# A MoE layer kernel: a small slot table for the first eight blocks, and the bias products placed around it

**Profiler page.** How to read it: one execution, slowest core, us unless ns; L and a number is a source line. 1 busy time by engine, 2 the same in 40 slices (tenths; PEclk the granted TensorE clock), 3 DMA queues, 4 the chain that set the end, 5 groups by cost and what they waited for, 6 DMA issues and landing times.

```text
span 1557.2 us, 53881 instructions
## 1 busy us (share of the span) xinstructions
PE 1413.7 (91%) x22298; PEld 897.4 (58%) x22299; DVE 589.3 (38%) x1770; ACT 251.1 (16%) x730; POOL 326.6 (21%) x518
## 2 busy tenths in 40 slices
PE   4988999978968879999999999999999999998896
PEld 2554556644445546666666666666666666664553
DVE  1158896455473223333333333333333333322232
ACT  2133345432101001010101011111111111110000
POOL 1200000000022213232323232222322222221222
PEclk8999999988968989999999999999999999998998
DMA  9962110010358997979797999999999999999993
GB/s 367 316 241 109 55 55 1 1 67 15 132 230 314 413 418 277 414 270 413 274 406 275 411 396 413 400 405 409 398 410 413 413 416 413 413 413 415 416 411 125
DMA packets 88330, 473.09 MB, mean 304 GB/s; under 512 B 12324, under 2 KB 21768, under 8 KB 39144
## 3 DMA queue, kind: packets, MB, share of 16 engines
q1 hardware_dynamic: 72208, 451.86, 70.8%
q0 software_dynamic: 15664, 20.36, 5.8%
q10 hardware_dynamic: 424, 0.43, 0.1%
HBM read 460.02 MB, written 14.42 MB: 305 GB/s over the span
## 4 chain that ended last, share of the span: by engine, by line
PE 56%; DMA 17%; DVE 17%; ACT 4%; issue 3%; SPq 3%; DVEq 0%; POOL 0%; POOLq 0%; ACTq 0%
PE psum L1094 16%; PE psum L1072 14%; DMA W<-w_down 13%; PE psum L1054 7%; PE psum L796 6%; PE psum L860 3%; DMA W<-w_up 2%; SPq L335 2%; PE psum L1080 2%; DVE SMALL L1510 2%; DVE SMALL L1505 2%; DMA W<-w_in 2%; ACT SMALL L715 2%; DVE W L1182 1%; DVE SMALL L1508 1%
## 5 line engine op out<-in xcount | busy, mean ns | idle before, releaser
L1054 PE MATMUL psum<-W,SMALL 128*32 128x128 f32 x9984 | 338.2, 280 | 11.1 <-DMA W<-w_up 11.1
L1094 PE MATMUL psum<-W,SMALL 128*32 128x256 f32 x4992 | 312.5, 390 | 22.3 <-DMA W<-w_down 16.3
L1072 PE MATMUL psum<-W,SMALL 128*32 128x256 f32 x4992 | 287.4, 382 | 27.2 <-issue 25.2
L1054 PEld LDWEIGHTS psum<-W,SMALL 128*32 128x32 f32 x9984 | 279.6, 109 | 46.6 <-DMA W<-w_up 13.9
L1072 PEld LDWEIGHTS psum<-W,SMALL 128*32 128x32 f32 x4992 | 161.5, 111 | 145.1 <-issue 43.7
L1094 PEld LDWEIGHTS psum<-W,SMALL 128*32 128x32 f32 x4992 | 147.0, 111 | 136.3 <-DMA W<-w_down 23.4
L1505 DVE TENSOR_TENSOR SMALL<-psum,biasT 128x256 f32<-128x256 f32 x78 | 33.1, 425 | 455.1 <-PE psum L1080 455.1
L796 PE MATMUL psum<-W 128*128 128x512 f32 (+1 forms) x384 | 167.8, 571 | 2.6 <-DMA W<-w_in 2.6
L493 POOL DMA_INDIRECT out<-SMALL,gidx x78 | 124.5, 1596 | 75.2 <-POOL SMALL L490 68.0
L711 ACT ACTIVATE SMALL<-psum 128x256 f32<-128x256 f32 x78 | 30.0, 384 | 669.1 <-PE psum L1072 669.1
L478 POOL COPY SMALL<-SMALL 128x256 f32<-128x256 f32 x78 | 31.2, 400 | 442.4 <-PE psum L1028 442.4
(11 more groups left out here) (258 smaller groups left out, 1240.7 us busy)
## 6 DMA issues: line engine op xcount, KB each, us to landing
W<-w_up SPq DMA_DIRECT2D x128, 1024.0 KB, 27.4
W<-w_gate SPq DMA_DIRECT2D x128, 1024.0 KB, 20.9
W<-w_down SPq DMA_DIRECT2D x128, 1024.0 KB, 29.2
W<-w_ada SPq DMA_DIRECT2D x12, 2048.0 KB, 13.9
W<-w_in SPq DMA_DIRECT2D x5, 2048.0 KB, 7.6
W<-w_out SPq DMA_DIRECT2D x1, 4096.0 KB, 13.2
W<-x SPq DMA_DIRECT2D x4, 512.0 KB, 15.7
W<-x SPq DMA_DIRECT2D x1, 2048.0 KB, 7.8
```

What stands on the lines that cost most here:

```text
L1054: ins = pe.matmul(bank[2 + hf][BS * q:BS * q + BS, 0:P], xT[:, k % 2, k // 2, :], w, start=(k == 0), stop=(k == KT - 1))
L1072: ins = pe.matmul(bank[0][BS * q:BS * q + BS, 0:DQ], xT[:, k % 2, k // 2, :], GATE[s][:, k, DQ * q:DQ * q + DQ], start=(k == 0), stop=(k = ...
L1094: ins = pe.matmul(bank[6][BS * q:BS * q + BS, 0:DQ], aT[:, 4 * hf + i, :], DOWN[s][:, k, DQ * q:DQ * q + DQ], start=(k == 0), stop=(k == K ...
```

**Old kernel.**

- time, median of 3 runs: 1559.34 us (1556.43 to 1561.86)
- the profiled execution's own time: 1559.16 us
- its span in the profile: 1557.2 us
- TensorE matmul busy: 1413.7 us (91%)
- VectorE busy: 589.3 us (38%)
- GpSimd busy: 326.6 us (21%)
- moved by DMA: 473.09 MB, mean 304 GB/s
- by kind in the chain that ended last: PE 56%, DMA 17%, DVE 17%

**Computes.**

```python
top_vals, top_idx = lax.top_k(logits, TOP_K)          # 4 of 32
gates = jax.nn.softmax(top_vals, axis=-1)
...
def expert_block(args):
    xb, e = args
    g = jnp.minimum(xb @ w_gate[e] + b_gate[e], SWIGLU_LIMIT)
    u = jnp.clip(xb @ w_up[e] + b_up[e], -SWIGLU_LIMIT, SWIGLU_LIMIT)
    a = g * jax.nn.sigmoid(SWIGLU_ALPHA * g) * (u + 1.0)
    return a @ w_down[e] + b_down[e]
...
contrib = ybuf[dest].astype(jnp.float32) * g_s[:, None]
y = jax.ops.segment_sum(contrib, tok_s, num_segments=T)
x = x + g2 * y
```

**Modification.** Between the slot positions and the full one-hot matrices VectorE now builds a one-hot matrix of 8 columns (RH0), with all of LH right behind it. TensorE multiplies the two into a table of 8 columns, and VectorE decodes it into the indices of the first eight blocks. GpSimd takes the first gather from these, ahead of its second multiplication of token columns; the first three gathers read only columns of the small table. Its store of the first tile of x2 comes behind the third gather instead of behind the first. The bias products stand as 3 before the small table, 2 between the small and the full tables, and 3 behind the transposes of the first block's rows (before: 4 ahead of the tables and 4 behind them). VectorE now scales the first block's rows before it decodes the full tables, and adds the last three bias products after both. The transposes of the gate matrix come one step earlier, and the first block waits for all bias additions before it reuses a PSUM bank.

```diff
@@ GpSimd
-            for hf in range(2):
+            def token_cols(hf):
                 js = slice(8 * hf, 8 * hf + 8)
                 pool.wait_ge(sem("raw_ready"), hf + 1)
                 pool.tensor_tensor(RH[:, js, MAXB:2 * MAXB], RAW[:, js],
                                    tokm[:, js].unsqueeze(2).to_broadcast([P, 8, MAXB]), ALU.mult) \
                     .then_inc(sem("token_cols"), 1)
 
-            pool.wait_ge(sem("cum_ready"), 1)
-            pool.wait_ge(sem("tabi_ready"), 1)
+            token_cols(0)
+            pool.wait_ge(sem("tabi_first"), 1)
             pool.wait_ge(sem("xhat_stored"), 16 * NT)
...
             pool.tensor_copy(gidx[:, 0:1], tabi[:, 0:1]).then_inc(sem("gidx_ready"), 1)
             pool.wait_ge(sem("gidx_ready"), 1)
             gather()
-
-            pool.wait_ge(sem("start_ready"), 1)
-            pool.dma_start(acc_dram[0:Q * P, :].rearrange("(p h) d -> p (h d)", h=Q), x2[:, 0, :]) \
-                .then_inc(sem("scattered"), 16)
+            token_cols(1)
+            pool.wait_ge(sem("cum_ready"), 1)
...
             for n in (1, 2):
...
                 gather()
+            pool.wait_ge(sem("start_ready"), 1)
+            pool.dma_start(acc_dram[0:Q * P, :].rearrange("(p h) d -> p (h d)", h=Q), x2[:, 0, :]) \
+                .then_inc(sem("scattered"), 16)
             pool.wait_ge(sem("start_stored"), 16 * (NT - 1))
+            pool.wait_ge(sem("tabi_ready"), 1)
@@ TensorE (the gate matrix's transposes now stand ahead of the order_mats product)
             pe.wait_ge(sem("routing_dve"), ROUTED["biasT_done"])
-            for n in range(4):
+            for n in range(3):
                 bias(n)
-
+            pe.wait_ge(sem("routing_dve"), ROUTED["first_cols"])
+            for j in range(16):
+                if j % 8 == 0:
+                    pe.wait_ge(sem("slots_ready"), j // 8 + 1)
+                ins = pe.matmul(bank[2][:, 0:FEW], LH[:, j, :], RH0[:, j, :], start=(j == 0), stop=(j == 15))
+            ins.then_inc(sem("routing_pe"), 1)
+            for n in range(3, 5):
+                bias(n)
             for j in range(16):
                 if j % 8 == 0:
                     pe.wait_ge(sem("onehot_ready"), j // 8 + 1)
                     pe.wait_ge(sem("token_cols"), j // 8 + 1)
                 ins = pe.matmul(bank[1][:, 0:2 * MAXB], LH[:, j, :], RH[:, j, :], start=(j == 0), stop=(j == 15))
             ins.then_inc(sem("routing_pe"), 1)
-            for n in range(4, 2 * NT):
-                bias(n)
...
             rows_in()
+            for n in range(5, 2 * NT):
+                bias(n)
...
                         pe.wait_ge(sem("gsb_ready"), b1)
+                        pe.wait_ge(sem("bias_added"), 2 * NT)
@@ VectorE
+            link(tt(RAW0, CT[:, C_BLOCK:C_BLOCK + FEW].unsqueeze(1).to_broadcast(w3),
+                    bpos.unsqueeze(2).to_broadcast(w3), ALU.is_equal))
+            tt(RH0, RAW0, tokm.unsqueeze(2).to_broadcast(w3), ALU.mult).then_inc(sem("routing_dve"), 1)
             for hf in range(2):
                 js = slice(8 * hf, 8 * hf + 8)
...
+                tt(LH[:, js], iota.unsqueeze(1).to_broadcast(g3(P)), spos[:, js].unsqueeze(2).to_broadcast(g3(P)),
+                   ALU.is_equal).then_inc(sem("slots_ready"), 1)
+
+            dve.wait_ge(sem("xhat_stored"), 16 * NT)
+
+            def onehot(hf):
...
+            onehot(0)
+            dve.wait_ge(sem("routing_pe"), ROUTED["first_done"])
+            link(ts(tf[:, 0:FEW], bank[2][:, 0:FEW], float(Q), qbase, ALU.mult, ALU.add))
+            link(ts(tf2[:, 0:FEW], tf[:, 0:FEW], float(Q * T - 1), None, ALU.min))
+            own(dve.tensor_copy(tabi[:, 0:FEW], tf2[:, 0:FEW]), "tabi_first", 1)
+            onehot(1)
...
-            for n in range(4):
+            for n in range(5):
                 add_bias(n)
...
+            dve.wait_ge(sem("xg_used"), 1)
+            scale_shift(1)
 
             dve.wait_ge(sem("routing_pe"), ROUTED["tables_done"])
...
-            dve.tensor_copy(tabi[:, 0:MAXB], tf2).then_inc(sem("tabi_ready"), 1)
+            dve.tensor_copy(tabi[:, FEW:MAXB], tf2[:, FEW:MAXB]).then_inc(sem("tabi_ready"), 1)
...
-            for n in range(4, 2 * NT):
+            for n in range(5, 2 * NT):
                 add_bias(n)
...
-            dve.wait_ge(sem("xg_used"), 1)
-            scale_shift(1)
```

More of the change, by code:

```diff
@@ L38 @@
 MAXB = 96
+FEW = 8
 ROUND = 12582912.0
@@ L41 @@
 ROUTED = {"logits_sb": 1, "mask_ready": 2, "gate_sub": 3, "biasT_done": 4, "ge_ready": 5, "order_mats": 6,
-          "starts_mat": 7,
-          "logits_T": 1, "brow_T": 2, "rank_done": 3, "order_rows": 4, "starts_done": 5, "gate_T": 6, "tables_done": 7}
+          "starts_mat": 7, "first_cols": 8,
+          "logits_T": 1, "brow_T": 2, "rank_done": 3, "gate_T": 4, "order_rows": 5, "starts_done": 6, "first_done": 7, "tables_done": 8}
 ALPHA = 1.702
@@ L216, in build @@
         RAW = W[:, 20480:20480 + 16 * MAXB].rearrange("p (j s) -> p j s", j=16)
+        RAW0 = H[:, 512:512 + 16 * FEW].rearrange("p (j s) -> p j s", j=16)
+        RH0 = H[:, 640:640 + 16 * FEW].rearrange("p (j s) -> p j s", j=16)
         one32 = ones[:, 0:NE]
@@ L222, in build @@
         MR = biasT[:, 256:512]
+        BIAS_BANK = (3, 4, 5, 6, 0, 3, 4, 5)
         psum = ctx.enter_context(nc.psum_tensor("psum", [P, 8 * 512], F32))
@@ L433, in _, with gather @@
             pool.tensor_tensor(gmat, w4[0], w4[2], ALU.add).then_inc(sem("gate_mat"), 1)
-            for hf in range(2):
+            def gather():
+                settle(pool, "pool")
+                pool.indirect_dma_start(out=xg, out_offset=None, in_=xhat_dram,
+                                        in_offset=bass.IndirectOffsetOnAxis(ap=gidx[:, 0:1], axis=0),
+                                        bounds_check=Q * T - 1, oob_is_err=True).then_inc(sem("gathered"), 16)
+            def token_cols(hf):
                 js = slice(8 * hf, 8 * hf + 8)
@@ L455, in _ @@
             gather()
-            pool.wait_ge(sem("start_ready"), 1)
-            pool.dma_start(acc_dram[0:Q * P, :].rearrange("(p h) d -> p (h d)", h=Q), x2[:, 0, :]) \
-                .then_inc(sem("scattered"), 16)
+            token_cols(1)
+            pool.wait_ge(sem("cum_ready"), 1)
+            total = pool.value_load(cum[0:1, NE:NE + 1], min_val=NE, max_val=MAXB - 1)
             pool.sem_inc(sem("ysb_ready"), 1)
@@ L990, in _ @@
             ins.then_inc(sem("routing_pe"), 1)
[L991 to L1002, removed]
             pe.wait_ge(sem("gate_mat"), 1)
@@ L1008, in _, with bias @@
             ins.then_inc(sem("routing_pe"), 1)
+            pe.wait_ge(sem("routing_dve"), ROUTED["order_mats"])
+            pe.matmul(bank[7][:, 64:160], ones[0:NE, :], ordmat, start=True, stop=True).then_inc(sem("routing_pe"), 1)
+            def bias(n):
+                t, hf = n // 2, n % 2
+                if n >= 5:
+                    pe.wait_ge(sem("bias_added"), n - 4)
+                pe.matmul(bank[BIAS_BANK[n]], GT[:, t * P:(t + 1) * P], BROW[:, 2, hf * 512:hf * 512 + 512],
+                          start=True, stop=True).then_inc(sem("bias_done"), 1)
+            pe.wait_ge(sem("routing_dve"), ROUTED["starts_mat"])
+            pe.matmul(bank[1][:, 256:288], ones[0:NE, :], starts, start=True, stop=True).then_inc(sem("routing_pe"), 1)
             pe.wait_ge(sem("gate_Te"), 1)
@@ L1440, in _ @@
             link(stt(spos, bpos, -float(BS), slotno, ALU.mult, ALU.add))
-            dve.wait_ge(sem("xhat_stored"), 16 * NT)
+            g3 = lambda n: [P, 8, n]
+            w3 = [P, 16, FEW]
+            link(tt(RAW0, CT[:, C_BLOCK:C_BLOCK + FEW].unsqueeze(1).to_broadcast(w3),
+                    bpos.unsqueeze(2).to_broadcast(w3), ALU.is_equal))
+            tt(RH0, RAW0, tokm.unsqueeze(2).to_broadcast(w3), ALU.mult).then_inc(sem("routing_dve"), 1)
             for hf in range(2):
                 js = slice(8 * hf, 8 * hf + 8)
[L1445 to L1450, removed]
+                tt(LH[:, js], iota.unsqueeze(1).to_broadcast(g3(P)), spos[:, js].unsqueeze(2).to_broadcast(g3(P)),
+                   ALU.is_equal).then_inc(sem("slots_ready"), 1)
+            dve.wait_ge(sem("xhat_stored"), 16 * NT)
+            def onehot(hf):
+                js = slice(8 * hf, 8 * hf + 8)
+                own(tt(RAW[:, js], CT[:, C_BLOCK:C_BLOCK + MAXB].unsqueeze(1).to_broadcast(g3(MAXB)),
+                       bpos[:, js].unsqueeze(2).to_broadcast(g3(MAXB)), ALU.is_equal), "raw_ready", hf + 1)
                 own(tt(RH[:, js, 0:MAXB], RAW[:, js], ge[:, js].unsqueeze(2).to_broadcast(g3(MAXB)), ALU.mult),
                     "onehot_ready", hf + 1)
+            onehot(0)
[4 more added lines that the diff above has]
+            onehot(1)
             def add_bias(n):
@@ L1459, in add_bias @@
                 dve.wait_ge(sem("bias_done"), n + 1)
-                own(tt(x2[:, t, cs], x2[:, t, cs], bank[3 + n % 4], ALU.add), "bias_added", n + 1)
```

(18 more changed lines are left out.)

**Estimate beforehand.** The prediction took the second expert's weight stream as the bound: full tables 4.3 us later, last addition near 480.7 against 475.39, an unchanged 4.6 us store, gate load near 485.4; sum +5.4 us, 1564.7 us, range 1557.5 to 1570.

**After the run.** The kernel needs nearly the same time, 0.49% more.

| | before | after |
|---|---|---|
| median of 6 runs | 1558.45 us (1556.43 to 1561.86) | 1567.15 us (1564.17 to 1568.64) |
| ratio, 95% interval | | 1.0049 [1.0035, 1.0063] |
| span of the profiled execution | 1557.2 us | 1564.9 us |
| TensorE matmul busy | 1413.7 us | 1423.3 us |
| second expert's first load issued, in the span | 480.00 us | 488.12 us |

The kernel became slower by 0.49% (0.0049 x 1558.45 = 7.6 us). The two spans differ by 7.7 us, the two medians by 8.7.

A forecast was written before the change was run, and what follows sets the result against it.

The forecast's parts named there:

- the weight stream bounds the kernel at this place: Second expert's loads, issued at 480.00 us once x2's last store landed: a shift of them should reach the end nearly whole.
- an earlier first block would bring nothing: First block on TensorE: starting it earlier only makes TensorE wait longer for the second expert's weights.
- the first block would start about 2.5 us sooner: First block, at 480.42 us before: may start some 2.5 us sooner because the first gather is brought forward.
- the small table would end near 466 us: TensorE's 32 matmul pieces for the small table, 0.25 us or somewhat less each, should end near 466 us.
- the end of the full tables: Full tables on the path of the stores: end near 474.4 us against 470.1 before, 4.3 us later.
- GpSimd's second multiplication of token columns: Ahead of the full tables' end: 2.51 us, coming only after the small table, done near 472 us.
- the rest behind the tables: VectorE scales first rows (to about 476), decodes (about 2.4 us), makes three additions (0.74 us each): end near 480.7 us.
- the loads were forecast 5.4 us later: Second expert's gate load: goes out near 485.4 us, after the same 4.6 us for the store; sum +5.4 us.

**Why the prediction was right about the direction and the time, and where it missed.**

The main cause: after the change the second expert's weight loads, which set the end, go out 8.1 us later (488.12 instead of 480.00 us in the span), because they wait for the stores of x2 and the stores now wait, through TensorE's and VectorE's queues, behind the small table. The time rose by 0.49%, 7.6 us. The evidence is this. The kernel before with nothing but a wait ahead of these loads was slower by 0.67% (0.50 to 0.84). The changed kernel with its small table kept, but with the bias additions and the stores moved ahead of the full tables, took 0.9991 of the time before (0.9980 to 1.0002). And in the traces of both kernels and of four variants the first of these loads is issued 22 to 32 us behind the slot positions, but from its issue to the end of the span it takes 1076.3 to 1078.5 us in each.

Point by point:

- That the weight stream bounds the kernel at this place and hands a shift on nearly whole held: the loads came 8.1 us later, the end 7.7 us. The chain of waits runs through the same loads in both kernels, and the DMA engines are full behind their start (share 1.02, 416 GB/s).
- That an earlier first block would bring nothing held too. With the small table built and unused the first block started 4.7 us later than in the changed kernel, and the ratio to before was 1.0050 against 1.0049. The loads went out somewhat sooner there, so a worth of one or two microseconds is not excluded.
- That the first block would start about 2.5 us sooner missed: 480.33 us against 480.42. The first gather did go out 4.5 us sooner (468.50 against 473.04), but TensorE transposes its rows only behind the full tables, at 477.25 against 477.10. Nothing hung on it.
- That the small table would end near 466 us held (465.80).
- The step that failed is the end of the full tables: forecast near 474.4 us, 4.3 us later than before; measured 477.41, 7.3 us later. The forecast let GpSimd's second multiplication of token columns (forecast to end near 472, measured 471.19) gate the second half of the tables, with 2.4 us behind it, and its sum held nothing for the two bias products between the small and the full tables, which took 3.78 us. In fact TensorE had no idle time at all between 455 and 480 us; its own queue set the end. Against before, the bias products start 1.5 us sooner (453.40 against 454.91 us), one of them more stands ahead of the tables (5.46 + 3.78 = 9.24 us against 7.19: 2 us more), and the small table adds 7.00 us; with the overlaps of neighbours the tables start 7.4 us later. They then take 7.98 us, as long as before. The forecast's own figures would have given this: 466 us for the end of the small table, 3.6 us for two bias products (half of the 7.19 us of four) and 8.09 us for the tables make 477.7.
- That the rest behind the tables is about one microsecond longer, for the scaling of the first rows, held roughly: from the tables' end to the last addition it took 5.8 us (477.41 to 483.25) against 5.3 (470.12 to 475.39). The last store took 0.3 us longer from there to the first load (4.9 against 4.6).
- So the loads were forecast 5.4 us later and came 8.1 us later, and the time was forecast at 1564.7 us and came out at 1567.15. The loads' wait for the stores, and the end's for the loads, held; the size was too small by the full tables' 3 us, and the reason given for their end was the wrong one.

Two things stay open. The TensorE clock rose later after the change, and how much of the tables' 7.3 us would go away with an earlier rise was not tried. And with the down load put ahead of the wait for the stores, the stream started 4.8 us sooner, but its up load landed only 3.0 us sooner and the median lay 3.3 us lower; whether the stores' traffic in the same DMA engines made the difference was not tested.

**What to carry to other kernels.**

Before moving work forward, ask which transfer the end hangs on and what that transfer waits for; here a load waited for a store that freed its buffer, and the work put ahead of that store, meant to start the first block sooner, delayed the end. An engine whose queue is full has no cheap insertions: count the new operation and whatever is moved ahead of the critical one at their measured lengths, and look for another engine's wait as the limit only where the queue is idle. An earlier start is worth nothing to a step that stands behind a later one in the consumer's queue.

**What the runs showed of the hardware.**

A product with few columns is not short. The small table moves 8 columns for each weight load, the full tables 192, and yet its 32 pieces took 7.00 us against 7.98. The two are not at the same clock: the small table ran at 0.50 throughout, the full tables at 0.50 for their first 5.2 us and at 1.00 behind that. At 0.50 the pieces of the full tables start every 0.32 us, at 1.00 every 0.16 us. The operations of line 1025 (duration ns min/median/max, first and last start us):

```profile
L1025 PEld LDWEIGHTS psum<-W x32: 288/333/333, 458.8 to 465.4; 128*128 128x128 f32 x32
L1025 PE MATMUL psum<-W x32: 361/361/382, 458.8 to 465.4; 128*128 128x8 f32 x32
```

and one weight load of the bias products, at the same clock:

```profile
454.40 0.33 PEld L1011 LDWEIGHTS psum<-W 32*128 32x128 f32 x1 [0.52 <-issue]
```

The pieces of the small table follow each other at 7.00/32 = 219 ns, two thirds of the 0.32 us that 192 columns take at this clock. Weight loads are busy for 6.97 of the 7.00 us, which fits a weight load that sets the pace; the matmul rows are as full, so this is argued and not shown. The Trainium skill ("TensorE: Matmul & The Clock Gate", section "LDWEIGHTS (loading the stationary operand)") says that a weight load takes time by its number of columns and not by its rows, so that 32x128 takes as long as 128x128. The trace agrees: at the clock of 0.50 the loads of both shapes took 0.33 us.

The granted clock rose later, though TensorE was busier. The windows (stretch, its length, TensorE's busy us with the count of its pieces, PEclk, DMA share, GB/s) after:

```profile
462.00:465.00 3.00, 3.00 (x15) 0.50 0.00 0
465.00:468.00 3.00, 3.00 (x7) 0.50 0.00 0
468.00:471.00 3.00, 3.00 (x7) 0.50 0.16 44
471.00:474.00 3.00, 3.00 (x11) 0.50 0.43 175
474.00:477.00 3.00, 3.00 (x18) 0.90 0.16 44
```

and before:

```profile
465.00:468.00 3.00, 3.00 (x12) 0.60 0.00 0
468.00:471.00 3.00, 3.00 (x16) 1.00 0.43 175
```

The clock left 0.50 (1.2 GHz) for 1.00 (2.4 GHz) between 465 and 468 us before and between 474 and 477 us after, when TensorE had shown no idle time in the rows since 453.4 us, 7.00 us of it in the 8-column products. In the other kernels with the small table it rose late too: with the bias products and stores ahead of the full tables the clock was 0.54 in 474 to 477 us, with the down load ahead of the stores 0.99 in 474 to 477 us, and with the small table built but unused 0.68 in 471 to 474 us. A full busy row alone did not tell which of the two clocks TensorE had. What exactly kept it down was not tried. The full tables straddle the rise in both kernels and take the same 8 us.
